# Dilated-attention logits of a head pair: the two heads interleaved over two halves of the keys, each in its own PSUM bank

## The diff under test

For the dilated heads, both steps 2 and 4 now handle both heads, step 2 for keys 0 to 351 and step 4 for keys 352 to 703. Within a step the six matmuls alternate between the row halves 0 to 63 and 64 to 127, each head into its own bank. VectorE makes four passes of 352 columns instead of two of 704, and a small minimum joins the halves of each head. Both exponents come at step 5; the first head's turns move from 5 and 7 to 6 and 8, and its values from 9 to 10. Memory attention stays as it was.

```diff
-AT_Q, AT_LOGITS, AT_TURN, AT_VALUES = 0, (2, 4), ((5, 7), (10, 12)), (9, 14)
+AT_Q, LOGITS_BY_HALF = 0, (2, 4)
+AT_EXPS = {"mem": (3, 5), "dil": (5, 5)}
+AT_LOGITS = (2, 4)
+AT_TURN = {"mem": ((5,), (10,)), "dil": ((6, 8), (10, 12))}
+AT_VALUES = {"mem": (9, 14), "dil": (10, 14)}
...
 # VectorE
+                if kind == "dil" and k in LOGITS_BY_HALF:
+                    half = LOGITS_BY_HALF.index(k)
+                    c = slice(half * (KEYS // 2), (half + 1) * (KEYS // 2))
+                    if half == 0:
+                        carry(sc_set, 1)
+                        carry(tab_ready, 2 * g + 2)
+                    carry(logits, 2 * a + half + 1)
+                    for hd in range(2):
+                        dve.tensor_tensor_reduce(sc[:, hd, c], ps[:, LB + hd, 0:KEYS // 2], tab[:, hd, c], 1.0, 3e38,
+                                                 ALU.add, ALU.min, least[:, hd, half:half + 1]).then_inc(half_least, 1)
+                        if half == 1:
+                            dve.wait_ge(half_least, 4 * g + 3 + hd)
+                            dve.tensor_tensor(amax[:, hd:hd + 1], least[:, hd, 0:1], least[:, hd, 1:2], ALU.min).then_inc(negmax_done, 1)
...
-                            carry(tab_ready, n - N_MEM + 1)
-                            carry(logits, n + 1)
-                            dve.tensor_tensor_reduce(sc[:, hd, 0:KEYS], ps[:, LB:LB + 2, :].rearrange("p a c -> p (a c)")[:, 0:KEYS], tab[:, hd, :], 1.0, 3e38,
-                                                     ALU.add, ALU.min, amax[:, hd:hd + 1]).then_inc(negmax_done, 1)
...
 # TensorE
+                if dil and k in LOGITS_BY_HALF:
+                    half = LOGITS_BY_HALF.index(k)
+                    if half == 0:
+                        pe.wait_ge(q_lo, a + 1)
...
+                        pe.wait_ge(negmax_done, 2 * a)
...
+                    else:
+                        pe.wait_ge(half_least, 4 * g + 2)
+                    c = slice(half * (KEYS // 2), (half + 1) * (KEYS // 2))
+                    heads = [(slice(hd * DH, (hd + 1) * DH), ps[:, LB + hd, 0:KEYS // 2]) for hd in range(2)]
+                    for n, (qT, kT) in enumerate(((qT_hi, kT_hi), (qT_hi, kT_lo), (qT_lo, kT_hi))):
+                        for r, out_ in heads:
+                            mm = pe.matmul(out_, qT[r, :], kT[r, c], start=n == 0, stop=n == 2)
+                    mm.then_inc(logits, 1)
...
-                        for c in range(0, KEYS if dil else MEM, 512):
-                            w = min(512, KEYS - c) if dil else MEM
-                            out_ = ps[:, LB + c // 512 if dil else LB + hd, 0:w]
-                            khi, klo = (kT_hi[r, c:c + w], kT_lo[r, c:c + w]) if dil else (mkT_hi[r, g, :], mkT_lo[r, g, :])
-                            pe.matmul(out_, qT_hi[r, :], khi, start=True, stop=False)
-                            pe.matmul(out_, qT_hi[r, :], klo, start=False, stop=False)
-                            mm = pe.matmul(out_, qT_lo[r, :], khi, start=False, stop=True)
-                        mm.then_inc(logits, 1)
```

More of the change, by code:

```diff
@@ L430, in build @@
         amax, aden, arden = (small[:, 60 + 2 * i:62 + 2 * i] for i in range(3))
+        least = ssx2[:, 0:4].rearrange("p (a b) -> p a b", b=2)
         yst, inv2 = small[:, 66:70], small[:, 70:78]
@@ L465, in build @@
         at_hi_done, at_lo_done, gate_w_in, hi_pool, gated = sems("at_hi_done", "at_lo_done", "gate_w_in", "hi_pool", "gated")
-        at_hi_early, at_lo_early = sems("at_hi_early", "at_lo_early")
+        at_hi_early, at_lo_early, half_least = sems("at_hi_early", "at_lo_early", "half_least")
         tab_landed = sems("tab_landed0", "tab_landed1")
@@ L919, in attention @@
                     for t in range(2 if kind == "dil" else 1):
-                        if k == AT_TURN[hd][t]:
+                        if k == AT_TURN[kind][hd][t]:
                             m, b0, nb = turns(kind, n, t)
@@ L924, in attention @@
                             act.activation(pT_hi[:, b0:b0 + nb, :], ps[:, TB, 0:nb * P].rearrange("p (b c) -> p b c", c=P), ACT.Copy).then_inc(p_hi, 1)
-                    if k == AT_LOGITS[hd] + 1:
+                    if k == AT_EXPS[kind][hd]:
                         act.wait_ge(negmax_done, n + 1)
@@ L1313, in attention @@
                     if k == AT_LOGITS[hd]:
-                        if kind == "dil":
-                            carry(sc_set, 1)
-                            carry(tab_ready, n - N_MEM + 1)
-                            carry(logits, n + 1)
-                            dve.tensor_tensor_reduce(sc[:, hd, 0:KEYS], ps[:, LB:LB + 2, :].rearrange("p a c -> p (a c)")[:, 0:KEYS], tab[:, hd, :], 1.0, 3e38,
-                                                     ALU.add, ALU.min, amax[:, hd:hd + 1]).then_inc(negmax_done, 1)
-                        else:
+                        if kind == "mem":
                             dve.wait_ge(logits, n + 1)
@@ L1329, in attention @@
                                               r32(pT_hi[:, b0:b0 + nb, :]), ALU.subtract).then_inc(p_lo, 1)
-                    if k == AT_VALUES[hd]:
+                    if k == AT_VALUES[kind][hd]:
                         dve.wait_ge(exps, n + 1)
@@ L1623, in attention @@
                     pe.transpose(ps[:, TB, 0:P], qnat[:, pair * P:(pair + 1) * P], ident[:, :]).then_inc(q_turned, 1)
+                if dil and k in LOGITS_BY_HALF:
+                    half = LOGITS_BY_HALF.index(k)
+                    if half == 0:
+                        pe.wait_ge(q_lo, a + 1)
+                        pe.wait_ge(evac_act, SEC_NO[f"dk{g}"] + 1)
+                        pe.wait_ge(evac_dve, SEC_NO[f"dk{g}"] + 1)
+                        pe.wait_ge(negmax_done, 2 * a)
+                        pe.wait_ge(m_lo, g + 2 if g < PAIR5 else g + 3)
+                    else:
[6 more added lines that the diff above has]
+                    mm.then_inc(logits, 1)
                 for hd in range(2):
@@ L1626, in attention @@
                     r = slice(hd * DH, hd * DH + DH)
-                    if k == AT_LOGITS[hd]:
+                    if not dil and k == AT_LOGITS[hd]:
                         pe.wait_ge(q_lo, a + 1)
-                        sec = f"dk{g}" if dil else "mw"
-                        pe.wait_ge(evac_act, SEC_NO[sec] + 1)
-                        pe.wait_ge(evac_dve, SEC_NO[sec] + 1)
+                        pe.wait_ge(evac_act, SEC_NO["mw"] + 1)
+                        pe.wait_ge(evac_dve, SEC_NO["mw"] + 1)
                         if n > 0:
                             pe.wait_ge(negmax_done, n)
[L1635 to L1639, removed]
-                        for c in range(0, KEYS if dil else MEM, 512):
-                            w = min(512, KEYS - c) if dil else MEM
-                            out_ = ps[:, LB + c // 512 if dil else LB + hd, 0:w]
-                            khi, klo = (kT_hi[r, c:c + w], kT_lo[r, c:c + w]) if dil else (mkT_hi[r, g, :], mkT_lo[r, g, :])
-                            pe.matmul(out_, qT_hi[r, :], khi, start=True, stop=False)
-                            pe.matmul(out_, qT_hi[r, :], klo, start=False, stop=False)
-                            mm = pe.matmul(out_, qT_lo[r, :], khi, start=False, stop=True)
-                        mm.then_inc(logits, 1)
+                            pe.wait_ge(exps, n - 1)
+                        out_ = ps[:, LB + hd, 0:MEM]
+                        pe.matmul(out_, qT_hi[r, :], mkT_hi[r, g, :], start=True, stop=False)
+                        pe.matmul(out_, qT_hi[r, :], mkT_lo[r, g, :], start=False, stop=False)
+                        pe.matmul(out_, qT_lo[r, :], mkT_hi[r, g, :], start=False, stop=True).then_inc(logits, 1)
                     for t in range(2 if dil else 1):
-                        if k == AT_TURN[hd][t]:
+                        if k == AT_TURN[kind][hd][t]:
                             m, b0, nb = turns(kind, n, t)
```

## The program it belongs to

```python
def dilated_attention(q, k, v, rel_bias):      # 12 heads, DIL_PATTERNS = ((128,1),(512,4),(2048,16))
    for window, dil in DIL_PATTERNS:
        ...
        logits = jnp.einsum('bghnqc,bghnkc->bghnqk', qb, kb) + bias
        logits = jnp.where(mask, logits, NEG_INF)
        mx = jnp.max(logits, axis=-1, keepdims=True)
        p = jnp.exp(logits - mx)
        den = jnp.sum(p, axis=-1, keepdims=True)
        o = jnp.einsum('bghnqk,bghnkc->bghnqc', p, vb) / den
        ...
```

## Where the time went without the edit

| what | value |
|---|---|
| time, median of 3 runs | 664.11 us (663.49 to 664.47) |
| the profiled execution's own time | 664.57 us |
| its span, slowest core (all: 659.6 to 662.8) | 662.8 us |
| TensorE (PE) busy | 640.7 us (97%) |
| TensorE weight loads (PEld, overlap PE) | 570.6 us (86%) |
| VectorE (DVE) busy | 281.8 us (43%) |
| ScalarE (ACT) busy | 355.6 us (54%) |
| GpSimd (POOL) busy | 389.1 us (59%) |
| chain that ended last | PE 84%, DVE 6%, ACT 4%, DMA 2%, issue 2% |

### Its profile

The page is one execution under the profiler, slowest core; times in us unless marked ns, Lnnn a source line. Parts: engine busy times, 40 slices in busy tenths (PEclk is TensorE's granted clock), DMA queues, the critical chain, the costliest instruction groups (busy, mean ns, idle before and its releaser), DMA issues.

```text
span 662.8 us, 10624 instructions; the slowest of 8 cores (659.6 to 662.8 us)
## 1 busy us (share of the span) xinstructions
PE 640.7 (97%) x3902; PEld 570.6 (86%) x3902; DVE 281.8 (43%) x480; ACT 355.6 (54%) x678; POOL 389.1 (59%) x332
## 2 busy tenths in 40 slices
PE   7999999999989999999999999999999999999993
PEld 6888988888978888888999899999979999999672
DVE  3898545454792111112411312311234243342786
ACT  6788255764953444444543745546473334343674
POOL 1342427647665666666456666567676586666682
PEclk7999999999999999999999999999999999999997
DMA  8998433544455777777766757646577343456682
GB/s 245 262 247 247 140 109 97 168 118 114 114 166 149 191 192 199 205 199 204 186 162 186 186 161 207 174 137 171 190 176 173 111 128 94 152 140 207 211 250 64
DMA packets 65879, 113.20 MB, mean 171 GB/s; under 512 B 12087, under 2 KB 18423, under 8 KB 65828
## 3 DMA queue, kind: packets, MB, share of 16 engines
q1 hardware_dynamic: 62704, 106.10, 57.6%
q0 software_dynamic: 2000, 4.79, 2.8%
q10 hardware_dynamic: 1124, 1.63, 0.9%
HBM read 111.39 MB, written 6.99 MB: 179 GB/s over the span
## 4 chain that ended last, share of the span: by engine, by line
PE 84%; DVE 6%; ACT 4%; DMA 2%; issue 2%; POOL 1%; ACTq 0%; DVEq 0%
PE ps L1535 28%; PE ps L1483 5%; PE ps L1484 5%; PE ps L1485 5%; PE ps L1463 5%; PE ps L1466 4%; PE ps L1469 4%; PE ps L1439 4%; PE ps L1437 4%; PE ps L1438 4%; ACT w_hi L715 2%; PE ps L1598 2%; PE ps L1666 1%; DVE at_lo L1292 1%; PE ps L1657 1%
## 5 line engine op out<-in xcount | busy, mean ns | idle before, releaser
L638 POOL TENSOR_TENSOR w_lo<-w_raw,w_hi 128x512 fp32r<-128x512 f32 x236 | 312.1, 1344 | 199.4 <-ACT w_hi L715 197.7
L715 ACT ACTIVATE w_hi<-w_raw 128x512 fp32r<-128x512 f32 (+1 forms) x314 | 188.0, 622 | 143.7 <-PE ps L1485 44.0
L1535 PE MATMUL ps<-hTa_hi,w_hi 128*128 128x352 f32 (+1 forms) x352 | 93.6, 347 | 4.2 <-ACT hTb_hi L724 2.8
L1032 DVE TENSOR_TENSOR w_lo<-w_raw,w_hi 128x512 fp32r<-128x512 f32 x62 | 55.6, 902 | 80.7 <-ACT w_hi L715 80.5
L1535 PE MATMUL ps<-hTa_lo,w_hi 128*128 128x352 f32 (+1 forms) x352 | 88.1, 331 | 0.0
L1483 PE MATMUL ps<-w_hi,hTa_hi 128*128 128x256 f32 x288 | 81.7, 284 | 0.6 <-POOL w_lo L638 0.5
L1484 PE MATMUL ps<-w_lo,hTa_hi 128*128 128x256 f32 x288 | 80.5, 279 | 0.0
L1485 PE MATMUL ps<-w_hi,hTa_lo 128*128 128x256 f32 x288 | 80.4, 279 | 0.0
L1535 PE MATMUL ps<-hTa_hi,w_lo 128*128 128x352 f32 (+1 forms) x320 | 79.9, 331 | 0.0
L1535 PEld LDWEIGHTS ps<-hTa_hi,w_hi 128*128 128x128 f32 x352 | 58.2, 191 | 9.9 <-ACT hTb_hi L724 3.2
L1535 PEld LDWEIGHTS ps<-hTa_lo,w_hi 128*128 128x128 f32 x352 | 58.5, 190 | 0.0
(11 more groups left out here) (254 smaller groups left out, 1225.4 us busy)
## 6 DMA issues: line engine op xcount, KB each, us to landing
w_raw<-in_w_units SPq DMA_DIRECT2D x274, 256.0 KB, 4.0
w_raw<-in_x_units SPq DMA_DIRECT2D x32, 256.0 KB, 3.5
xta<-in_x_t SPq DMA_DIRECT2D x15, 384.0 KB, 5.4
bias_tables<-bias_rows SPq DMA_DIRECT2D x24, 160.0 KB, 4.2
over_v<-in_w_units SPq DMA_DIRECT2D x14, 256.0 KB, 4.1
w_raw<-in_w_units SPq DMA_DIRECT2D x16, 192.0 KB, 5.0
tab<-bias_tables POOLq DMA_DIRECT2D x12, 256.0 KB, 3.8
xtb<-in_x_t SPq DMA_DIRECT2D x16, 128.0 KB, 6.1
```

Of the source, the lines that this page charges most:

```text
L638: pool.tensor_tensor(low(u), raw(u), r32(w_hi[:, u % PARTS, :]), ALU.subtract).then_inc(lo_pool, 1)
L715: act.activation(dst[:, 0:n], src[:, 0:n], ACT.Copy).then_inc(hi_done, 1)
L1535: mm = pe.matmul(out_, wt, (thi, tlo)[part], start=first and n == 0 and opens, stop=final and n == len(passes) - 1 and closes)
```

## Forecast, written ahead of the run

TensorE was taken to bound five of six pairs; five times (0.96 - 0.2) gives 3.8 us, with about half the last pair's saving 4.3 us, so 664.1 - 4.3 = 659.8 us, range 657.8 to 663.4.

## Timing with the edit

The edit saved 0.68% of the run time.

The changed kernel takes 660.01 us (median of 7 runs) beside 664.47 us for the kernel before in the same series. The ratio is 0.9932, with a 95% interval of 0.9915 to 0.995: between 3.3 and 5.6 us faster, 4.5 us at the middle. The profiled execution took 659.11 us. Medians and ratios leave out or outweigh a few executions in which a die ran at a lower clock.

A forecast was written before the change was run, and what follows sets the result against it.

The forecast's parts named there:

- TensorE alone sets the pace for five of the six pairs: In five pairs TensorE is busy 24.72 of 25 us, other engines under 17, so time saved there shortens the kernel.
- the row halves run side by side and save 0.96 us a pair: Logits matmuls on the two row halves overlap, so a pair streams in 0.96 us instead of 1.92 us.
- The return behind a visit: Going back from half-height logits to full-height matmuls costs about 0.11 us, twice a pair as before.
- the softmax would then wait some 0.2 us a pair: Before the first turn, TensorE waits some 0.2 us a pair for the softmax, now on a shorter lead.
- The working behind the 0.2 us: Softmax after the second half estimated at 2.1 us, against two key steps, twelve matmuls or 1.9 us, before the first turn.
- The further wait that was held possible at the second turn: Perhaps as much again as 0.2 us at the second turn, where ScalarE has the other head's exponent first.
- The sum for five pairs: Five pairs, each saving 0.96 us less a 0.2 us wait, together give 3.8 us.
- The 658.4 us given for no wait at all: Kernel time forecast if TensorE never waits for the softmax: 658.4 us.
- only about half of the last pair's saving comes through: Last pair, where VectorE is busy 21.05 of 25 us: about half its saving counts, raising 3.8 to 4.3 us.
- The strongest way to the other side: Row halves do not overlap and pairs pay 0.2 to 0.4 us new waits: 665.7 us; slower overall given 0.07.

## Review

### Why the prediction was right

**Main cause.** The kernel became 4.5 us faster (ratio 0.9932, 0.9915 to 0.995) because TensorE streams the logits of the two heads at the same time, one from partitions 0 to 63 and one from 64 to 127. Six 352-column matmuls alternating between the row halves take 0.68 us from the first of them to the next key matmul; the same six from one row half take 1.15 us. With the second head's logits also made from partitions 0 to 63 and nothing else altered, the kernel took 1.0018 of the time before, and the period of a pair went back from 25.03 to 25.88 us, where it had been 25.92 us. The forecast was 659.8 us in a range of 657.8 to 663.4 us, and 660.01 us was measured.

**That TensorE alone sets the pace for five of the six pairs** held. TensorE's saving there, less its new wait, came off the period of a pair, which fell from 25.92 to 25.03 us, and in a window of 25 us TensorE was busy 25.00 with no other engine above 17.62.

**That the row halves run side by side and save 0.96 us a pair** held, and the term was a little small. Two heads took 2.40 us of TensorE and take 1.36 us, so the saving is 1.04 us. Of it 0.96 us is streaming. The other 0.08 us comes from the two visits to half-height matmuls: between the first of them and the next key matmul there is 0.20 us beside the streaming (0.68 - 0.48) where there was 0.24 us (1.20 - 0.96). The return behind a visit, 0.43 us to the second key line instead of 0.32 us, cost the same before and after, as the prediction had it. The Trainium skill, "TensorEngine Tiling (Array Packing)", Key Properties, says that different tiles can execute matmuls in parallel. With a source line for each head, so that the records tell them apart, the trace agrees: the two heads' first passes start 0.01 us apart.

**That the softmax would then wait some 0.2 us a pair** held. The first turn started 0.10 us late and its return took 0.41 us instead of 0.35 us, 0.16 us together. Placing the turns one step later took 0.18 us off the period, so that is about the price of the shorter lead. The working behind the 0.2 us was a comparison of 2.1 us for the softmax with 1.9 us for two key steps. The softmax took 2.06 us, from the end of the second step's logits (516.95 + 0.32) to the weight load of the turn at 519.33. The key steps took 2.03 us, from 517.21 to 519.24, where the turn was due, because the first of them carries the return of about 0.1 us that was left out here. So the late start alone is half of what was put, and the slower turn, which was not in the working, makes up most of the rest. The further wait that was held possible at the second turn did not come in the five pairs, whose key lines between the turns had their usual distances. In the last pair TensorE did stand idle before that turn, on every core; on core 1:

```profile
625.44 0.41 PE L1677 MATMUL ps<-ident,sc 128*128 128x128 f32 x2 [0.17 <-issue]
```

"Issue" means that the profile shows nothing that it waited for, so the cause of this wait stays open.

**The sum for five pairs** came out larger than forecast: 3.8 us was forecast (five times 0.96 - 0.2) and 4.48 us was measured between the starts of the first and the last pair on core 1, 0.90 us a pair instead of 0.76. The term that was mis-sized is the net saving of a pair: 0.08 us of the 0.14 us by the cheaper visits, 0.02 to 0.04 us by a wait that was somewhat smaller than 0.2 us, and a few hundredths that no run took apart. The 658.4 us given for no wait at all is the whole saving of all six pairs; with the last pair at half, as in the forecast itself, it would have been 658.8 us. That the whole time came within 0.3 us of the forecast is partly luck: five pairs and the last one gained 5.0 us in the profiled executions where 4.3 us was forecast, and the interval of the measured gain, 3.3 to 5.6 us, holds both.

**That only about half of the last pair's saving comes through, 0.5 us,** was right in the mean: from the last pair's start to the end of the core it was 45.6 us before and 45.1 us after over the eight cores, though single cores range from 1.0 us less to 0.2 us more. VectorE is busy 21.85 of 25 us in this stretch. Two waits of TensorE grew there on every core: the wait of 0.17 us before the second turn is new, and one for GpSimd's low parts went from 0.5 or 0.6 us to 0.7 us. They account for most of what did not come through; the rest was not separated.

**The strongest way to the other side, no overlap and new waits of 0.2 to 0.4 us a pair, at 665.7 us,** did not come about, since the row halves do overlap. The kernel with both heads on one row half makes its condition true and took 666.17 us beside 664.90 us before in that series. That its price came close is luck, as the loss did not lie where it was put. The regular pairs were no slower than before (25.88 against 25.92 us): their two visits to the logits were 0.10 us shorter, 2.30 us instead of 2.40 us, and the softmax's wait gave little more than half of that back. The loss was 0.7 us in the first pair, whose period was 28.13 us (482.91 to 511.04) where it had been 27.42 us, and 0.4 us behind the last pair's start. The first pair's loss was a wait of 0.62 us for an exponent that stood behind a single small VectorE instruction, the first head's minimum, which took 0.9 us where 0.16 us is usual. So those 0.7 us are no part of what the row halves are worth.

**What part of the change matters.** The alternation of the two heads within a step does not: with one head's three passes ahead of the other's the kernel took 0.9936 of the time before (0.9916 to 0.9955) and the period stayed 25.03 us. What matters is that matmuls of both row halves stand together in TensorE's program, which the old placing, one head at step 2 and the other at step 4, ruled out. Whether each head needs a bank of its own was not tried.

### What to carry to other kernels

Where a contraction is only 64 deep and its operands lie in both partition halves, put the matmuls of the two halves next to each other in TensorE's program; alternating them and putting one half's three first did equally well. Six of 352 columns then cost 0.68 us instead of 1.15 us. Before counting the gain, look at what the pairing does to the consumers: here both softmaxes came together and the first turn had a shorter lead, which cost about 0.18 us of the 1.04 us a pair, and turns one step later won that back. A gain of 0.9 us in a period of 25 us, or of 0.18 us, is read more surely from the distance of two recurring rows in the trace than from the time of the whole kernel, whose interval here was 2.3 us wide.

### What the runs showed of the hardware that was not expected

The matmuls of the two row halves did not run in program order. With the three passes of the first head ahead of the three of the second in the program, the second head's first pass started 0.01 us after the first head's first (511.69 and 511.68 us), 0.26 us ahead of the first head's second (511.95 us). The same holds for the weight loads: the second head's first starts at 511.69 us and the first head's second at 511.78 us. The kernel's time bears this out apart from the records. In program order only one matmul of each head would find a partner, and a step would take 1.00 us (an estimate: 0.68 us and two more matmuls of 0.16 us), some 3 us more over the kernel. With one head's passes ahead of the other's in the program the kernel took 659.65 us, where it took 660.01 us with the heads alternating. The Trainium skill, "TensorE: Matmul & The Clock Gate", Part 3: Packing small matmuls, says that matmuls start and end in strict program order. That does not agree with these starts, and the measurement decides, as far as the kernel's order is the order in which TensorE was given the matmuls: the records show when each ran, and not whether something ahead of TensorE had changed their places. Within one row half the three passes of a head did keep their order.
